# Dilated attention: more slots for statistics and outputs, and the later groups' loads issued by ScalarE

## The diff under test

The statistics get 8 slots (4 before) and the copied-out tiles 4 (2 before), with four store semaphores. SyncE still issues the first four groups' loads and every store. The loads of groups 4 to 11 are issued by ScalarE, on its own queue, behind the copy-out of the last tile of the group that leaves the ring. The transfers are the same.

```diff
+    OUTS, STATS = 4, 8
-        stats = st.sb("stats", [P, 4, 2, HEADS])
+        stats = st.sb("stats", [P, STATS, 2, HEADS])
-        o_sb = st.sb("o_sb", [P, 2, AW])
+        o_sb = st.sb("o_sb", [P, OUTS, AW])
-        stored = [st.sem("stored0"), st.sem("stored1")]
+        stored = [st.sem(f"stored{r}") for r in range(OUTS)]
...
# VectorE, bias and lowest
-                    if c == 0 and t >= 4:
-                        dve.wait_ge(stored[t % 2], 32 * (t // 2 - 1))
+                    if c == 0 and t >= STATS:
+                        dve.wait_ge(stored[t % OUTS], 32 * ((t - STATS) // OUTS + 1))
...
# ScalarE
                 def copy_out(t):
                     act.wait_ge(pair_done, PAIRS * (t + 1))
-                    if t >= 2:
-                        act.wait_ge(stored[t % 2], 32 * (t // 2))
-                    act.activation(o_sb[:, t % 2, :], o_ps[:, t % 2, :], ACT.Copy).then_inc(o_copied, 1)
+                    if t >= OUTS:
+                        act.wait_ge(stored[t % OUTS], 32 * (t // OUTS))
+                    act.activation(o_sb[:, t % OUTS, :], o_ps[:, t % 2, :], ACT.Copy).then_inc(o_copied, 1)
...
                     if n >= LO and (n - LO) % PAIRS == PAIRS - 1:
-                        copy_out((n - LO) // PAIRS)
+                        t = (n - LO) // PAIRS
+                        copy_out(t)
+                        g = t // J + RING - 1
+                        if t % J == J - 1 and RING <= g < groups:
+                            load(act, g)
...
# SyncE
                 for g in range(RING):
-                    load(g)
+                    load(sp, g)
                 for t in range(len(tiles)):
                     store(t)
-                    g = t // J + RING - 1
-                    if t % J == J - 1 and RING <= g < groups:
-                        load(g)
```

More of the change, by code:

```diff
@@ L479, in attention, with load @@
         o_copied = st.sem("o_copied")
-        stored = [st.sem("stored0"), st.sem("stored1")]
+        stored = [st.sem(f"stored{r}") for r in range(OUTS)]
         def tokens(dil, m):
             return ds((m // dil) * P * dil + m % dil, P, dil)
+        def load(queue, g):
+            b, dil = g // NG, PATTERNS[g // NG][1]
+            cols = slice(g % NG * GRP, (g % NG + 1) * GRP)
+            landed = group_loaded[g % RING]
+            queue.dma_start(q_t[:, g % RING, :, :], qt_dram[b][:, :, cols].rearrange("c p n -> p c n"))\
+                .then_inc(landed, 16)
+            queue.dma_start(k_t[:, g % RING, :, :], kt_dram[b][:, :, cols].rearrange("c p n -> p c n"))\
+                .then_inc(landed, 16)
+            if dil < J:
+                source = v_dram[cols, :].rearrange("(j i) f -> i j f", i=P)
+            elif dil == J:
+                source = v_dram[cols, :].rearrange("(i j) f -> i j f", i=P)
+            else:
+                source = v_dram.rearrange("(i r) f -> i r f", r=dil)[:, g % NG * J:(g % NG + 1) * J, :]
+            queue.dma_start(v_t[:, g % RING, :, :], source).then_inc(landed, 16)
         with nc.Block() as block:
@@ L598, in lowest @@
                                                         in1=bias[:, b % 2, h, (2 - blocks) * P:], scale=1.0, scalar=3e38,
-                                                        op0=ALU.add, op1=ALU.min, accum_out=stats[:, t % 4, 0, h:h + 1])
+                                                        op0=ALU.add, op1=ALU.min, accum_out=stats[:, t % STATS, 0, h:h + 1])
                     last.then_inc(sm_ready, 1)
@@ L629, in exponentials @@
                         row = probs[:, n % PROBS, half, 0:blocks * P]
-                        last = act.activation(row, row, ACT.Exp, scale=-1.0, bias=stats[:, t % 4, 0, h:h + 1],
-                                              accum_out=stats[:, t % 4, 1, h:h + 1])
+                        last = act.activation(row, row, ACT.Exp, scale=-1.0, bias=stats[:, t % STATS, 0, h:h + 1],
+                                              accum_out=stats[:, t % STATS, 1, h:h + 1])
                     last.then_inc(p_ready, 1)
@@ L667, in store @@
                     sp.wait_ge(o_copied, t + 1)
-                    sp.dma_start(o_dram[b][tokens(dil, m), :], o_sb[:, t % 2, :]).then_inc(stored[t % 2], 16)
-                    sp.dma_start(stats_dram[b][tokens(dil, m), :], stats[:, t % 4, :, :].rearrange("p a h -> p (a h)"))\
-                        .then_inc(stored[t % 2], 16)
+                    sp.dma_start(o_dram[b][tokens(dil, m), :], o_sb[:, t % OUTS, :]).then_inc(stored[t % OUTS], 16)
+                    sp.dma_start(stats_dram[b][tokens(dil, m), :], stats[:, t % STATS, :, :].rearrange("p a h -> p (a h)"))\
+                        .then_inc(stored[t % OUTS], 16)
                 for g in range(RING):
-                    load(g)
+                    load(sp, g)
                 for t in range(len(tiles)):
                     store(t)
-                    g = t // J + RING - 1
-                    if t % J == J - 1 and RING <= g < groups:
-                        load(g)
-                for u in range(2):
-                    sp.wait_ge(stored[u], 32 * (len(tiles) // 2))
+                for u in range(OUTS):
+                    sp.wait_ge(stored[u], 32 * (len(tiles) // OUTS))
 class Norm:
```

## What the kernel has to compute

```
DILATED_PATTERNS = ((128, 1), (512, 4), (2048, 16))     # window, dilation
def dilated_branch(q, k, v, slopes, window, dil):
    # queries and keys by stride dil, in blocks of 128; each block sees itself and the one before
    s = jnp.einsum('bhrnqd,bhrnkd->bhrnqk', qb, kk) * (hd ** -0.5)
    s = s - slopes * (dist * dil)
    s = jnp.where(valid, s, NEG_INF)
    lse = jax.nn.logsumexp(s, axis=-1)
    p = jnp.exp(s - lse[..., None])
    o = jnp.einsum('bhrnqk,bhrnkd->bhrnqd', p, vv)
    return o, lse
# then softmax over the three lse weighs the three outputs
```

## Baseline

| | before |
|---|---|
| median of 3 runs | 3363.84 us (3349.46 to 3367.56) |
| profiled execution | 3364.83 us, span 3362.9 us |
| TensorE busy over the span | 2946.9 us (88%) |
| mean granted TensorE clock | 0.932 |
| VectorE, ScalarE busy | 1699.0 us (51%), 1400.0 us (42%) |
| first and last score product of attention | 450.4 us, 785.7 us |
| last copy-out of attention | 791.6 us |

### One profiled run, no edit

How to read it: one execution, slowest core, us unless ns; L and a number is a source line. 1 busy time by engine, 2 the same in 40 slices (tenths; PEclk the granted TensorE clock), 3 DMA queues, 4 the chain that set the end, 5 groups by cost and what they waited for, 6 DMA issues and landing times. The chain is left out here.

```text
span 3362.9 us, 53674 instructions
## 1 busy us (share of the span) xinstructions
PE 2946.9 (88%) x14990; PEld 2448.9 (73%) x14991; DVE 1699.0 (51%) x3049; ACT 1400.0 (42%) x2164; POOL 1000.2 (30%) x1232
## 2 busy tenths in 40 slices
PE   7899969996995699747869999999999999999980
PEld 6777758985883477536658888888887878888870
DVE  3212257655771344556645555555565555555536
ACT  2112246653330344421124545555565555555532
POOL 1000000000220011327624444444444445444434
PEclk9999989966997899968989999999999999999995
DMA  3233264434653221253467788888888888888746
GB/s 126 83 119 149 114 232 150 152 118 147 192 185 122 85 69 69 94 172 88 101 236 224 225 226 259 238 248 245 243 267 263 241 251 249 239 242 244 225 100 217
DMA packets 197607, 609.66 MB, mean 181 GB/s; under 512 B 34761, under 2 KB 67018, under 8 KB 167810
## 3 DMA queue, kind: packets, MB, share of 16 engines
q1 hardware_dynamic: 131890, 378.88, 32.3%
q0 software_dynamic: 55312, 186.49, 23.2%
q10 hardware_dynamic: 10304, 42.99, 3.3%
HBM read 437.88 MB, written 170.39 MB: 181 GB/s over the span
## 5 line engine op out<-in xcount | busy, mean ns | idle before, releaser
L101 PE MATMUL exp_gu<-exp_gu_hi,exp_xt_hi 128*128 x1280 | 514.5, 402 | 6.5 <-DVE exp_gu_lo L2227 5.4
L103 PE MATMUL exp_gu<-exp_gu_hi,exp_xt_lo 128*128 x1280 | 501.4, 392 | 0.0
L102 PE MATMUL exp_gu<-exp_gu_lo,exp_xt_hi 128*128 x1280 | 499.3, 390 | 0.0
L2227 DVE TENSOR_TENSOR exp_gu_lo<-exp_raw_gu,exp_gu_hi (+1 forms) x128 | 293.6, 2295 | 165.7 <-ACT exp_gu_hi L2165 165.7
L2293 POOL TENSOR_TENSOR exp_gate_tile<-exp_gate_tile 128x1 f32<-128x1 f32 x160 | 90.1, 563 | 777.5 <-DMA acc<-exp_out,exp_put_rows 563.8
L2294 POOL DMA_INDIRECT acc<-exp_out,exp_put_rows x160 | 272.4, 1702 | 31.6 <-issue 23.5
L101 PEld LDWEIGHTS exp_gu<-exp_gu_hi,exp_xt_hi 128*128 128x128 f32 x1280 | 242.5, 189 | 51.8 <-issue 7.1
L101 PE MATMUL exp_y<-exp_dn_hi,exp_ht_hi 128*128 x640 | 265.7, 415 | 16.1 <-ACT exp_out L2189 12.8
L103 PEld LDWEIGHTS exp_gu<-exp_gu_hi,exp_xt_lo 128*128 128x128 f32 x1280 | 240.7, 188 | 52.5
L102 PEld LDWEIGHTS exp_gu<-exp_gu_lo,exp_xt_hi 128*128 128x128 f32 x1280 | 241.4, 189 | 45.3
L2237 DVE TENSOR_TENSOR exp_xt_lo<-exp_tp,exp_xt_hi 128x1024 fp32r<-128x1024 f32 x161 | 197.2, 1225 | 115.7 <-ACT exp_xt_hi L2176 115.3
(11 more groups left out here) (325 smaller groups left out, 6335.5 us busy)
## 6 DMA issues: line engine op xcount, KB each, us to landing
exp_raw_gu<-in_exp_gate SPq DMA_DIRECT2D x64, 1024.0 KB
exp_raw_gu<-in_exp_up SPq DMA_DIRECT2D x64, 1024.0 KB
exp_raw_dn<-in_exp_down SPq DMA_DIRECT2D x64, 1024.0 KB, 11.8
qt<-proj_out ACTq DMA_DIRECT2D x12, 1024.0 KB, 6.1
kt<-proj_out ACTq DMA_DIRECT2D x12, 1024.0 KB, 6.0
attn_q_t<-qt SPq DMA_DIRECT2D x12, 1024.0 KB, 5.8
attn_k_t<-kt SPq DMA_DIRECT2D x12, 1024.0 KB, 8.3
attn_v_t<-v SPq DMA_DIRECT2D x12, 1024.0 KB, 10.3
```

The source lines that it names most:

```text
L101: pe.matmul(out, a_hi, b_hi, start=first, stop=False)
L102: pe.matmul(out, a_hi, b_lo, start=False, stop=False)
L103: return pe.matmul(out, a_lo, b_hi, start=False, stop=last)
L2227: dve.tensor_tensor(by_chunk(gu_lo, s, part), raw_chunk(s, part), f32(by_chunk(gu_hi, s, part)), ALU.subtract).then_inc(gu_cut, 1)
```

## A guess before measuring

The prediction took TensorE to bound the stage from about 450 to 792 us. Its terms summed to 3364 - 35 - 5 + 8 = 3332 us, raised to 3336 us for a likely later clock fall, 8 times in 10 between 3320 and 3374 us.

## Measured

Change in run time: -1.2%.

| | before | after |
|---|---|---|
| median | 3365.70 us (4 runs, 3349.46 to 3376.53) | 3327.55 us (4 runs, 3320.06 to 3329.16) |
| profiled execution | 3364.83 us, span 3362.9 us | 3327.11 us, span 3325.2 us |
| mean granted clock | 0.932 | 0.943 |
| first score product, last copy-out of attention | 450.4, 791.6 us | 450.8, 754.2 us |

The ratio is 0.9884, with a 95% interval of 0.9848 to 0.9919: faster by 1.2%. Ratios and intervals rest on all runs, so they can differ a little from the quotient of two medians. The medians differ by 38 us and the last copy-outs by 791.6 - 754.2 = 37.4 us, so nearly all of it came inside attention.

The account below looks back on a forecast made before the run.

Parts of the forecast that it names:

- The clock term: Attention after the 702 us gap: 88 us at half clock would take 53 us at full clock, 35 us to win.
- The "if": The condition on the 35 us: that the TensorE gap at 702 us is what dropped the clock.
- The gaps themselves: Attention: waits in the third pattern (VectorE 3.19 us, TensorE 2.49 us) and near 590 us; removing both wins about 5 us.
- the two waits: One behind a load in the third pattern, VectorE 3.19 us; a second of about 3 us near 590 us.
- ScalarE's time to issue: Eight loads in attention at about 2.5 us of issue each, exponentials queued behind; 8 us added in all.
- TensorE's lead: TensorE's lead of three pairs in attention, estimated to hide all but 1 us of each load's issue on ScalarE.
- The separate queue: Loads off the stores' queue in attention; with more statistics slots it takes away both waits, about 5 us.
- bare sum: Whole kernel: 3364 - 35 - 5 + 8 = 3332 us, before allowing for a later fall in clock.
- likeliest case: Whole kernel at 3336 us: the sum of 3332 us plus an allowance for some later fall in clock.
- the 4 us for the clock: Allowance between 3332 and 3336 us, as some fall in clock later in the attention stage was called likely.

## Looking back

### Why the time fell as predicted, and which terms were off

**The main cause.** The change won 37.4 us in attention, and 33.4 us of them are TensorE's clock, which a late slot of statistics had cost. The kernel before had four slots of statistics. The first store of statistics issued behind a 3 MB load in the third pattern took 9.1 us to land, and VectorE needed its slot after about 6 us in the short tiles there. VectorE waited 3.19 us, TensorE stood 2.49 us, and TensorE's clock fell to half and stayed there for some 85 us. With eight slots of statistics and nothing else changed the kernel took 3330.26 us against 3366.02 us before in the same comparison (ratio 0.9920, 0.9882 to 0.9958); with the outputs' four slots alone it took 3369.22 us, no gain.

**The clock term.** The prediction made 35 us of it, if the gap was what dropped the clock. The last 14 tiles, less the gap, took 33.4 us longer before than after. It had counted 88 us at half clock, up to the stage's end, where the clock was back after some 85 us, and 185 matmuls in 20 us at full clock, where the third pattern holds 180. The "if" was the uncertain step, and it held: with a 3.03 us gap put back at tile 36 of the kernel after, and no store involved, the median was 3364.06 us, 36.5 us above after. The Trainium skill (TensorE: Matmul & The Clock Gate, "HAM oscillation — how this bites in real kernels") describes a loop in which a wait for a transfer follows each short burst of matmuls and returns the clock to half. The trace of before agrees in part: the clock fell behind the gap of 2.49 us, but not behind the one of 2.21 us, and the one fall lasted some 85 us with no second gap.

**The gaps themselves.** The prediction took about 5 us for the two waits; the trace of before has 2.49 + 2.21 = 4.7 us on TensorE, and both are gone.

**ScalarE's time to issue: the term that was wrong.** The prediction charged eight loads with 2.5 us of issue each, 1 us of it past TensorE's lead, 8 us in all. It came to about nothing: with all loads back on SyncE and the slots of after, the kernel took 3326.78 us against 3327.55 us. Two sizes were off. The three issues took 1.43 us on ScalarE's queue, not 2.5 us, since the load of the values took 0.53 us where that load in before showed 1.50 us (with the new slots and the loads on SyncE it took 0.50 us there too, so the queue is not what shortened it). And they overlap ScalarE's own work. The timeline of ScalarE in the kernel after, at the last load:

```profile
703.10 0.37 ACTq L490 DMA_DIRECT2D attn_q_t<-qt  x1
...
703.41 0.39 ACT L647 ACTIVATE attn_probs<-attn_probs,attn_stats 128x128 f32<-128x128 f32 x1
703.50 0.53 ACTq L492 DMA_DIRECT2D attn_k_t<-kt  x1
...
703.80 0.57 ACT L656 ACTIVATE attn_o_sb<-attn_o_ps 128x512 f32<-128x512 f32 x1
704.06 0.53 ACTq L500 DMA_DIRECT2D attn_v_t<-v  x1
704.63 0.40 ACT L647 ACTIVATE attn_probs<-attn_probs,attn_stats 128x128 f32<-128x128 f32 x1 [0.26 <-issue]
```

Exponentials and the copy-out run on while the queue issues; ScalarE stood 0.26 us. Over attention such waits sum to 1.1 us.

**The separate queue: credited and worth nothing.** The prediction said that more slots *and* a separate queue take away both waits. With the separate queue alone and the old slots the kernel took 3373.95 us (ratio 0.9997, 0.9969 to 1.0025): the store next to the load still took 8.7 us, VectorE waited 2.76 us, TensorE stood 2.08 us and the clock fell. The reasoning that the store was late because it stood *behind* the load in one queue failed. Counted from the load's first issue, a store issued 4.1 us behind it on the same queue had landed after 13.2 us; with two queues a store issued 6.2 us behind it had also landed after 13.2 us. The Trainium skill (DMA: Bandwidth & Descriptors, "Issuing engines are not separate DMA queues") says that transfers started by different engines run on the same 16 DMA engines and interleave. On that point this case's runs agree, with 8.7 us on separate queues beside 9.1 us on one.

**The number.** The prediction's bare sum was 3332 us and its likeliest case 3336 us, with 4 us put on for a clock that might fall again; measured 3327.55 us. Without the 8 us for issuing and the 4 us for the clock, its own terms give 3364 - 35 - 5 = 3324 us. With the two terms as measured it is 3364 - 33.4 - 4.5 = 3326 us. So the likeliest case was some 8 us too high: 12 us of costs that did not come, less what the clock and the gaps were sized too high and the spread of the medians.

**What stays open.** Why the clock returned within some 4 us after a 3.30 us gap in the second pattern, and not for some 85 us in the third. The tiles behind the gap differ: two key blocks a tile against one, and 212 against 180 matmuls in 20 us at full clock. No run changed that alone. It is open too why a few runs of the same kernels escape: with the gap put back one run in ten took 3335.5 us, and the kernel before had two such runs in sixteen (3335.3 and 3336.4 us). None of these was traced, so the gap is shown to make the loss likely and not certain.

### What to carry to other kernels

Price a short wait on TensorE not by its length but by the clock behind it: look at the granted clock just after the gap and ask whether the work that follows has brought it back elsewhere. Here 2.5 us of waiting cost about 36 us with the clock, and a gap of 3.3 us ahead of denser work cost 4 us.

When a small store shares the DMA engines with a large load, give its buffer enough slots to outlast the load; moving one of the two to another issuing engine did not make the store land sooner.

Split such a change before keeping all of it: of three parts (statistics' slots, outputs' slots, queue) the first carried the gain, and the other two alone gave none (3369.22 and 3373.95 us).

### What the runs showed of the hardware

- The granted clock fell to half with gaps of 2.08, 2.49, 2.75 and 3.03 us on TensorE in the third pattern. In the second it did not fall behind the 2.21 us gap of the profiled run before, nor behind one of 1.90 us with the outputs' slots alone. It did, for some 4 us, behind one of 3.30 us. With the separate queue alone it also fell behind one of only 1.97 us, was near 0.50 from 586 to 592 us, and was back at 1.00 by 594 us. The length of the gap alone doesn't decide.
- At half clock TensorE was shown as busy for 82.3 us on end, and the clock stayed at 0.50 through them. It came back near 788.7 us, 3 us before the last copy-out. With the gap put back, and with the separate queue alone, it was still at 0.50 at the end of the stage. A full "busy" row does not say that the clock will rise.
- The same kernel before ran between 3335.3 and 3378.9 us in 16 runs. Its two fastest (3335.3 and 3336.4 us) had a mean granted clock of 0.941, the rest 0.927 to 0.933; so in some executions most of that loss does not happen. With the separate queue alone one run of ten took 3340.3 us at 0.941.
- A transfer issued by ScalarE cost its queue 0.37 to 0.53 us in the median (0.75 us at the most), and ScalarE's arithmetic went on meanwhile.
- The first 8 KB store behind a 3 MB load took 4.7 to 9.1 us to land on the same queue (before, issued 4 to 7 us behind the load's first issue) and 7.7 to 9.2 us on another (after, issued 1.7 to 1.9 us behind it), against 1.8 us at the least.
